# First tile's last 15 down steps among the third tile's projections, second layer's casts at chunks only, 16 blocks written back by the second tile

## The edit

Slot 1 keeps the first 9 of tile 0's 24 down steps; the other 15 go into slot 2, one after each of the projections `Pf`, `Pi`, `Pg`, `Pq` of tile 2. The rest of slot 2 gets its own order. Of the 34 layer-0 FFN blocks, 16 of gate and up (those whose number is no multiple of 4) are cast on load by tile 0 and by tile 1, and written back by tile 1. The second layer's casts are issued after every second chunk of tiles 2 to 7, and no longer after down steps; their semaphore becomes two, one for FFN and one for mixer blocks.

```diff
--- before.py
+++ after.py
@@ -111,6 +111,11 @@
 
 def load_y(p):
     return [("xy", p, q) for q in range(NC // 2)]
+
+
+def first_down():
+    steps = with_ends(0, down_steps(0))
+    return steps[:10], steps[10:]
 
 
 def slot_steps(s):
@@ -286,21 +291,79 @@
             out.append(("xl", 2, q))
             F(1)
         F(NCH)
-        down = with_ends(0, down_steps(0))
-        out += down[:8]
+        down, _ = first_down()
+        out += down[:4]
         for c in range(NC):
             nm("sq", c)
             if c:
                 nm("sa", c - 1)
         nm("sa", 7)
-        out += down[8:12]
+        out += down[4:7]
         nm("nd")
-        out += down[12:15]
+        out += down[7:8]
         nm("ns")
-        out += down[15:17]
+        out += down[8:]
+        nm("nh", *range(NC))
+        return out
+    if s == 2:
+        _, down = first_down()
+
+        def with_down(name, *ks):
+            for k in ks:
+                add(name, k)
+                while down:
+                    out.append(down.pop(0))
+                    if not (down and down[0][0] == "st"):
+                        break
+
+        with_down("Pf", 0, 1, 2, 3)
+        add("Ln", 0)
+        with_down("Pi", 0, 1, 2, 3)
+        add("Sc", 0)
+        with_down("Pg", 0, 1, 2, 3)
+        add("Ed", 0)
+        add("Eb", 0)
+        with_down("Pq", 0, 1, 2, 3)
+        out += down
+        out += load_y(p) + [("xl", 3, q) for q in range(4)]
+        add("kp", 0)
+        add("kt", 0, 1)
+        add("Pv", 0, 1, 2, 3)
+        add("Pu", 0, 1, 2, 3)
+        add("vs", 0)
+        y(*range(NC))
+        end_y()
+        add("sp", 0)
+        nF("ns")
+        add("sp", 1)
+        nF("nh", *range(NC))
+        F(1)
+        add("sp", 2)
+        F(1)
+        add("sp", 3)
+        F(1)
+        add("vn", 0)
+        F(1)
+        add("po", 0, 1, 2, 3)
+        F(1)
+        add("pn", 0, 1, 2, 3)
+        F(1)
+        add("gn", 0)
+        F(1)
+        add("z", 0, 1)
+        F(1)
+        add("z", 2, 3)
+        next_stats()
+        F(1)
+        nm("nd")
+        F(1)
+        nm("ns")
+        F(1)
         for c in range(0, NC, 2):
             nm("nh", c, c + 1)
-        return out + down[17:]
+            F(1)
+        F(NCH)
+        return out + with_ends(p, down_steps(p))
     if s < NT:
         out += load_y(p)
         if nxt:
@@ -760,7 +823,8 @@
         w_in = [semaphore("%s%d_loaded" % u) for u in units]
         w_cast = [semaphore("%s%d_cast" % u) for u in units]
         w_kept = [semaphore("%s%d_kept" % u) for u in units]
-        w1_cast = semaphore("layer1_weights_cast")
+        ffn1_cast = semaphore("layer1_ffn_weights_cast")
+        mix1_cast = semaphore("layer1_mixer_weights_cast")
         xn_in = [semaphore("xn%d_loaded" % i) for i in range(4)]
         x0_in = [semaphore("first_x%d_loaded" % i) for i in range(4)]
         xr_in = [semaphore("xr%d_loaded" % i) for i in range(4)]
@@ -838,7 +902,7 @@
         pv_base = {s: sum(2 * nkb_of[i] for i in range(NT, s)) for s in range(NT, NST + 1)}
 
         def keeping_tile(b):
-            return 0
+            return 0 if b >= NCH or b % 4 == 0 else 1
 
         def cast_on_load(ring, i):
             tile, b = (fblocks if ring == "F" else mblocks)[i]
@@ -1913,10 +1977,6 @@
                         begun.append(("M", mno[s, b]))
                     if final == (what, st[2]) and not (s == 0 and b < NPROJ):
                         ended.append(("M", mno[0 if s == 1 and b < NPROJ else s, b]))
-            if s == 0 and what == "D":
-                ended = [(ring, i) for ring, i in ended if i < NBF - NWF]
-            if (what, s) == ("Pi", 2) and st[2] == 0:
-                ended += [("F", i) for i in range(NBF - NWF, NBF)]
             return begun, ended
 
         def wait_used(eng, ring, i):
@@ -1961,7 +2021,7 @@
                 if tile == (2 if b < NPROJ else 1):
                     eng.wait_ge(*kept_at["M", mno[0, b]])
             if tile == NT:
-                eng.wait_ge(w1_cast, 16 * (NBF + NBM[1]))
+                eng.wait_ge(*((ffn1_cast, 16 * NBF) if ring == "F" else (mix1_cast, 16 * NBM[1])))
             eng.dma_start(out=dst[:, 0:n], in_=src[:, 0:n]).then_inc(sem, 16)
 
         def refill(eng, ring, i, casting):
@@ -1980,8 +2040,8 @@
                 ins.then_inc(pool_step, 1)
                 return n_step
 
-            to_cast = [(wffnb_d[1, b], wffn_d[1, b], ffn_block(b)[0]) for b in range(NBF)]
-            to_cast += [(wmixb_d[1][b], wmix_d[1][b], n) for b, (n, _, _) in enumerate(mixer_blocks(NT))]
+            to_cast = [(wffnb_d[1, b], wffn_d[1, b], ffn_block(b)[0], ffn1_cast) for b in range(NBF)]
+            to_cast += [(wmixb_d[1][b], wmix_d[1][b], n, mix1_cast) for b, (n, _, _) in enumerate(mixer_blocks(NT))]
 
             def load_norm(s, q):
                 if s > 1:
@@ -2034,9 +2094,9 @@
 
             def cast_next(used):
                 if to_cast:
-                    dst, src, n = to_cast.pop()
+                    dst, src, n, cast = to_cast.pop()
                     pool.wait_ge(*used.full)
-                    pool.dma_start(out=dst[:, 0:n], in_=src[:, 0:n]).then_inc(w1_cast, 16)
+                    pool.dma_start(out=dst[:, 0:n], in_=src[:, 0:n]).then_inc(cast, 16)
 
             load(pool, "M", 0)
             pool.wait_ge(x0_in[2], 16)
@@ -2068,10 +2128,8 @@
                     pool.tensor_tensor(out=rstd16, in0=sumsq, in1=mhalf16, op=ALU.pow).then_inc(vrs.sem, 1)
                 for ring, i in block_steps(st)[1]:
                     refill(pool, ring, i, True)
-                if what == "F" and 2 <= st[1] < NT - 1 and st[2] % 2:
+                if what == "F" and 2 <= st[1] < NT and st[2] % 2:
                     cast_next(U[st[1], "u", st[2]])
-                if what == "D" and 2 <= st[1] < NT - 2 and st[3:] == (NG - 1, 1):
-                    cast_next(U[st[1], "d", st[2], 1])
             assert not to_cast
             for q in range(4):
                 pool.wait_ge(stored[q], 16 * (NST - 1))
```

## The computation

```python
for layer in range(2):
    h = rmsnorm(x, mix_norm[layer])
    if layer == 0:
        p = h @ w_in_even[0]
        q, f_pre, i, g, u, v = jnp.split(p, even_splits, axis=-1)
        a_out = hgrn2(q, f_pre, i, g, ...)                      # gated recurrence, chunks of 64
        b_out = spatial_gating(gelu(u), gelu(v), ...)
        x = x + concatenate([a_out, b_out], -1) @ w_out_even[0]
    else:
        ...                                                     # convolution module and latent attention
    h = rmsnorm(x, ffn_norm[layer])
    x = x + (silu(h @ ffn_gate[layer]) * (h @ ffn_up[layer])) @ ffn_down[layer]
return rmsnorm(x, final_norm)
```

## The kernel as it stood

| | |
|---|---|
| median of 3 runs | 3242.97 us (3238.26 to 3518.95) |
| profiled execution, its own time | 3241.66 us |
| span of its slowest core (core 5) | 3240.1 us |
| spans of the 8 cores | 3205.1 to 3240.1 us |
| mean granted TensorE clock, core 5 | 0.983 |
| TensorE busy | 3070.9 us (95%) |
| chain of waits, shares | PE 64%, DMA 11%, DVE 11%, issue 7%, ACT 6% |
| software DMA queue | 162.04 MB, 22.8% of 16 engines' span |
| hardware DMA queue | 438.67 MB, 43.5% |

### One profiled run, no edit

One profiled execution on the slowest core, in us unless ns is written; L12 is line 12 of the kernel. 1 busy time (PEld: TensorE's weight loads), 2 busy tenths in 40 slices (PEclk: granted clock), 3 DMA queues, 4 the chain that ended last, 5 costly groups with the idle time before them and its releaser, 6 DMA issues.

```text
span 3240.1 us, 49866 instructions; the slowest of 8 cores (3205.1 to 3240.1 us)
## 1 busy us (share of the span) xinstructions
PE 3070.9 (95%) x15833; PEld 1403.7 (43%) x15833; DVE 1662.4 (51%) x2582; ACT 1335.3 (41%) x1955; POOL 321.7 (10%) x565
## 2 busy tenths in 40 slices
PE   6987999989999899999999999999999999999998
PEld 2433444434344344444445444443444444445343
DVE  6662654635356363545454564645646556463543
ACT  6631544516154352434333444445433434443521
POOL 1111000110010001001111011110111001111000
PEclk9998999999999999999999999999999999999999
DMA  8799747797977978547676384572766637556234
GB/s 195 166 210 213 224 142 228 179 235 180 192 220 177 238 175 215 169 149 231 189 224 196 121 248 151 173 228 93 221 192 190 223 122 253 154 173 218 80 111 156
DMA packets 169048, 603.89 MB, mean 186 GB/s; under 512 B 22704, under 2 KB 22960, under 8 KB 167984
## 3 DMA queue, kind: packets, MB, share of 16 engines
q1 hardware_dynamic: 124704, 438.67, 43.5%
q0 software_dynamic: 44096, 162.04, 22.8%
HBM read 583.84 MB, written 88.34 MB: 207 GB/s over the span
## 4 chain that ended last, share of the span: by engine, by line
PE 64%; DMA 11%; DVE 11%; issue 7%; ACT 6%; DVEq 1%; POOL 0%; ACTq 0%; SPq 0%; POOLq 0%
PE ps L897 64%; DVE sb_arena L1524 4%; DMA sb_xr<-mid 3%; DMA sb_wF<-wffnb 3%; ACT sb_arena L1261 2%; DMA sb_xr<-x 2%; ACT L1261 2%; DMA sb_wF<-wffn 2%; DVE sb_ssum L1524 1%; DMA sb_wM<-wmixb 1%; DVE sb_arena L1532 1%; ACT sb_sq L1261 1%; DVE sb_hTF L1532 1%; DMA wffnb<-sb_wF 1%; DVE sb_act L1524 1%
## 5 line engine op out<-in xcount | busy, mean ns | idle before, releaser
L897 PE MATMUL ps<-sb_hTF,sb_wF 128*128 128x512 bf16 x5296 | 1169.5, 379 | 14.4 <-ACT sb_gb L1261 8.9
L897 PEld LDWEIGHTS ps<-sb_hTF,sb_wF 128*128 128x128 bf16 x5296 | 510.3, 98 | 633.9 <-issue 36.6
L897 PE MATMUL ps<-sb_act,sb_wF 128*128 128x512 bf16 x2816 | 644.8, 383 | 32.1 <-DMA sb_wF<-wffnb 18.4
L1524 DVE TENSOR_TENSOR sb_act<-sb_gb,ps 128x512 bf16<-128x512 bf16 x352 | 240.8, 686 | 584.2 <-PE ps L897 403.2
L1261 ACT ACTIVATE sb_arena<-ps 128x512 bf16<-128x512 f32 (+6 forms) x560 | 376.2, 712 | 343.2 <-PE ps L897 313.2
L1524 DVE TENSOR_TENSOR sb_arena<-sb_arena 128x512 f32<-128x512 f32 (+11 forms) x430 | 359.1, 852 | 134.6 <-ACT sb_arena L1261 105.3
L897 PEld LDWEIGHTS ps<-sb_act,sb_wF 128*128 128x128 bf16 x2816 | 267.2, 98 | 370.4 <-issue 73.8
L1261 ACT ACTIVATE sb_gb<-ps 128x512 bf16<-128x512 f32 x352 | 206.6, 595 | 490.0 <-PE ps L897 483.5
L897 PE MATMUL ps<-sb_hTm,sb_wM 128*128 128x512 bf16 x1744 | 390.3, 381 | 10.1 <-ACT sb_arena L1261 5.9
L1261 ACT ACT_TABLE_LOAD x163 | 209.1, 1283 | 409.4 <-PE ps L897 395.8
L1524 DVE TENSOR_TENSOR sb_xr<-ps,sb_xr 128x512 f32<-128x512 f32 x240 | 163.4, 688 | 385.3 <-PE ps L897 342.2
(11 more groups left out here) (120 smaller groups left out, 1907.0 us busy)
## 6 DMA issues: line engine op xcount, KB each, us to landing
sb_wF<-wffnb SPq DMA_DIRECT2D x450, 512.0 KB, 4.3
sb_wM<-wmixb SPq DMA_DIRECT2D x268, 512.0 KB, 6.0
sb_wF<-wffnb SPq DMA_DIRECT2D x60, 384.0 KB, 3.7
sb_xn<-mid POOLq DMA_DIRECT2D x36, 512.0 KB, 16.3
mid<-sb_xr POOLq DMA_DIRECT2D x32, 512.0 KB, 10.5
sb_wF<-wffn POOLq DMA_DIRECT2D x30, 512.0 KB, 12.0
wffnb<-sb_wF SPq DMA_DIRECT2D x30, 512.0 KB, 10.5
wffnb<-wffn POOLq DMA_DIRECT2D x30, 512.0 KB, 9.0
```

Source lines behind the costliest of these rows:

```text
L897: return pe.matmul(out, lhsT=lhsT, rhs=rhs, start=st, stop=sp, skip_group_check=True)
L1524: return dve.tensor_tensor(out=out, in0=in0, in1=in1, op=op)
```

## Forecast, written ahead of the run

TensorE was taken to bound most of the span, but to wait for weights behind full DMA engines where the change acts. 3243 - 27 + 15 - 2 gave about 3229 us; predicted 3228 us, range 3200 to 3258 us.

## Measured

The kernel now needs 1.4% less time.

| | before | after |
|---|---|---|
| median | 3244.5 us (4 runs) | 3199.18 us (4 runs) |
| ratio | | 0.9863, 95% interval 0.9844 to 0.9882 |
| slowest core (5 in both) | 3240.1 us | 3196.2 us |
| its granted clock | 0.983 | 0.986 |
| software DMA queue | 162.04 MB, 22.8% | 170.43 MB, 23.6% |

In some executions of either kernel the cores of one die were granted a lower clock and took longer (3481.92 us once after the change); the medians count these, the ratios leave them out.

The account below looks back on a forecast made before the run.

Parts of the forecast that it names:

- What bounds the first tile: From 213 to 319 us: DMA engines 0.99 busy, 37 us lost, 27.5 us as waits on float32 FFN blocks.
- The first tile's gain: First tile: sixteen write-backs leave, 15 down steps run among projections; about 27 of 37 lost us come back.
- the second tile's new waits: Second tile: 61 us of DMA put where 60 were free; about 15 us of new waits on casting loads.
- The casts: Layer-0 tiles: no down-step casts returns about 4 us in each of three, sixth boundary pays 10; net 2 us back.
- the 10 us charged to tile 6: Sixth layer-0 tile boundary, before without casts: newly having them was to cost 10 us.
- The way to a slower kernel that the prediction priced: Second tile: five buffers hold 22 chunks to some 5.5 us a block, losing 45 us, ending at 3260 us.

## Looking back

### Why the prediction came out too small

The main cause of the measured gain: the second layer's float32-to-bfloat16 casts no longer run after the down steps of tiles 2 to 5. With that part alone in the kernel before, the time fell to 3196.3 us, a ratio of 0.983; the full change gave 0.986. With four of eleven casts a tile put back after down steps the ratio was 1.005, about 60 us worse. Those casts did harm in two ways that the trace shows: down blocks landed in 12.8 us instead of 4.9, and the next tile's residual loads, issued behind a cast and a store on the same queue, in 18.3 us instead of 12.0, so that VectorE's residual add, and TensorE after it, came late. TensorE's waits of these two kinds fell from 36 to 4 us over tiles 2 to 5; TensorE also ran at a granted clock of 0.91 in the down stretch of tile 2 and at 0.96 after, at 0.94 and then 1.00 in that of tile 5. Whether the residual loads were late by their place behind the cast in the queue or because the DMA engines were full (98.5% busy, 85% after) no run tells apart; casts issued behind the loads and not ahead of them would.

**What bounds the first tile** was read rightly: the DMA engines at 0.99, 37 us lost from 213 to 319 us, 27.5 us of them in waits on float32 FFN blocks, which fell to 10.8 us with the change.

**The first tile's gain and the second tile's new waits.** The forecast was 27 us back and 15 us lost, 12 us net. By the trace, the end of tile 1's down steps came 8 us later on core 5 (2 us as the mean of the eight cores), not 12 us earlier. The first half was about right in its place: from 213 to 319 us a hundred more matmuls fitted, 22 us of work at 0.216 us each. The second half was too small, some 30 us lost on that core and not 15, for a reason that the sum left out. Waits on casting loads in tile 1 came to about 8 us; but the new order puts tile 2's transposes, tile 1's output projection and its norm together with few other matmuls between them. TensorE waited 3.7, 3.1, 2.4 and 4.6 us in a row on VectorE between 325 and 376 us, and its granted clock was 0.65 from 360 to 380 us. The forecast also took the order and the moved write-backs as one gain, and they are opposites. With the new order and all blocks written back by the first tile, tile 1's down steps ended at 517.0 us (mean of the cores); with the moved write-backs in the old order at 490.4; with neither at 500.6 to 501.7; with both at 500.2 to 504.5. Beside the casts alone (0.983) the two together brought no gain (0.986).

**The casts.** This is the step that failed: "leaving out the down-step casts returns about 4 us in each of three tiles, and the sixth layer-0 tile boundary newly pays 10: net 2 us back". They returned 49.5 us on the slowest core (43 us as the mean of the eight) between the end of tile 1's and of tile 6's down steps, and the 10 us charged to tile 6 did not come: 363 matmuls fitted into its 80 us for 366. The prediction compared a tile of 15 casts, which lost 16 us, with one of 12, which lost 11, and put the 11 us down to the eleven casts at chunks. With no down-step cast, eleven at chunks left 364 matmuls in 80 us, against 319 before and 366 in the tile that had no casts at all, so they cost 1 to 2 us at most. One unlike row carried a whole term. The twelfth cast of that tile did stand after its first pair of down steps, but that it made the other 10 us is not shown: 4.2 us of them were a wait for a mixer block whose load began 43 us after it. Of the 16 and 11 us that the prediction quoted for the two stretches, all but about 3 and 1 us came back.

**Luck.** The time missed the range by 1 us only because two misses worked against each other: by the means of the eight cores, the casts gave about 41 us more than forecast, and the order with the write-backs 14 us less.

**The way to a slower kernel that the prediction priced**, that tile 1, with its blocks cast, used and written back through five buffers, would run at the pace of the first and lose 45 us, did not come: the waits on its casting loads were 0.8, 2.4, 0.3 and 4.1 us.

**What stays open.** A cast does not cost a fixed time. With fifteen a tile at chunks, and none after down steps, the ratio was 0.998, and with the four additional ones at the first chunks, where a share of the DMA engines had looked idle, 1.006. How close they follow each other counts, and not how many they are: in both of these kernels the last tile with casts had only twelve and took 199.6 and 199.8 us, for 183 with eleven evenly spaced or with none. With eight issued in 40 us a cast took 4.4 us of sixteen engines for 2.5 us when spaced, and weight blocks landed in 20.5 us for 6.1. Cutting these casts into about a thousand more packets each left the weight blocks at 18.3 us, and in the kernel before at 13.4 us for 12.8. The Trainium skill, in DMA: Bandwidth & Descriptors, section Queues, rings and completion order, says that a DMA engine alternates between its queues packet by packet; by that rule large cast packets would hold up the weight queue, and these two runs do not bear it out as the cause, though packets so small made the casts themselves slower and the test is not a clean one. Whether the cores' casts, issued nearly together, slow each other at HBM was not tried.

### What to carry to other kernels

Put bulk background transfers where the engine that bounds the kernel has work already loaded, and neither among steps that eat a weight block every 3 us nor just ahead of the stores and loads that the next tile needs, on the same queue. Where tiles differ in several places of the same traffic, do not charge the rest of the loss to what they have in common: the tile with eleven casts at chunks and one among its down steps lost 11 us, the tile with eleven at chunks alone 1 to 2 us. Two parts of a change that meet in one stretch need a run each: here the new order cost 10 to 16 us and the moved write-backs brought 10 to 14, and together they looked like nothing. An idle share of the DMA engines over 60 us is no room for transfers in a burst; spacing is part of their cost.

### What the runs showed of the hardware

- A cast of 0.52 MB from HBM to HBM took 2.5 us of sixteen engines when casts were issued 7 to 15 us apart, and 4.4 us when eight were issued within 40 us.
- The same cast in about 1,000 more packets took 25.4 us to land for 11.4, and a 512 KB store behind such casts 37 us for 13.
- A burst of casts on one queue delayed another queue's loads threefold (20.5 us for 6.1) while the two queues together held 90% of the engines. By the Trainium skill, DMA: Bandwidth & Descriptors, section SWDGE vs HWDGE vs iDMA, a DMA that casts can be issued from GpSimd alone, so these casts cannot go to the other queue; no run here tried it.
